# One layer of a hybrid encoder on 8 cores: where the weight splits, the scan's first block and the sliding rows' split stand

### What does this kernel compute?

```python
n = rmsnorm(h, norm_mix_g[l])
proj = n @ w_in[l]                       # 2048 -> 5664
qkv_dn, z_dn, b_f, b_b, a_f, a_b, q_sw, k_sw, v_sw = split_proj(proj)
qkv_dn = short_conv(qkv_dn, conv_w[l])   # 5 taps, SiLU
y_dn = bidir_gated_deltanet(qkv_dn, z_dn, ...)   # 8 heads of 128, chunks of 64
y_sw = window_gqa(q_sw, k_sw, v_sw, attn_sink[l], bias_win)  # |i-j| <= 128
h = h + jnp.concatenate([y_dn, y_sw], axis=-1) @ w_out[l]
h = h + memory_cross_attn(rmsnorm(h, norm_x_g[l]), rmsnorm(mem, norm_mem_g[l]), ...)
f = rmsnorm(h, norm_ffn_g[l])
h = h + (jax.nn.silu(f @ w_gate[l]) * (f @ w_up[l])) @ w_down[l]   # D_FF 5632
return rmsnorm(h, norm_final_g)
```

```python
v_new = u_c - jnp.einsum('bhck,bhkv->bhcv', w_c, state)
o_c = jnp.einsum('bhck,bhkv->bhcv', q_c, state) + jnp.einsum('bhcs,bhsv->bhcv', a_c, v_new)
state = state * gl_c[..., None, None] + jnp.einsum('bhck,bhcv->bhkv', k_c, v_new)
```

### Which lines change?

In period 0 the events "hi" and "lo" leave their fixed slots: one pair stands at the start of slot 0 and one ahead of every fourth piece, for the tile two further on. The event "u0", the copy of the first chunk's values into `zb` that the scan's first product reads, moves from the head of slot 0 of period i+1 to the head of slot 22 of period i. The split of the sliding rows moves from slots 12 to 19 of period 7 to slots 0 to 7 of period 8, the two loads of these rows from between the tiles of z to behind the tiles 1 and 5 of q, and six instead of four tiles of `skv` are loaded ahead of `mem`, whose load waits for the whole split.

```diff
--- before.py
+++ after.py
@@ -251,9 +251,13 @@
         if i == 0 and s == SLOTS - 1:
             out.append(("rsw", 0))
         fill = [("dn", (i + 1) * 2 * KD + e) for e in range(2 * KD) if FILL_SLOTS[e] == s] if i < H - 1 else []
+        if i == 0 and s == 0:
+            out += [("hi", N_DN + KD // 2 + LEAD), ("lo", N_DN + KD // 2 + LEAD)]
         if s == 0:
-            out += ([("u0", 0)] if i else []) + fill[:1]
+            out += fill[:1]
             fill = fill[1:]
+        if i < H and s == 22:
+            out.append(("u0", i))
         if i >= 1 and s < len(SCAN):
             out.append(SCAN[s])
         if 1 <= i < H and s == 0:
@@ -263,20 +267,22 @@
                 out.append((kind, e))
         if i < H - 1 and s in (21, 22):
             out.append(("raw", 2 * (i + 1) + s - 21))
-        if i < H - 1:
+        if 0 < i < H - 1:
             out += [(kind, N_DN + (i + 1) * KD // 2 + at[s]) for kind, at in (("hi", HI_SLOTS), ("lo", LO_SLOTS)) if s in at]
-        out += fill
+        for piece in fill:
+            if i == 0 and piece[1] % 4 == 0:
+                out += [("hi", N_DN + piece[1] // 4 + LEAD), ("lo", N_DN + piece[1] // 4 + LEAD)]
+            out.append(piece)
         if i == H - 1:
             if s == KD:
                 out.append(("zev", 0))
             out.append(("z", s) if s < KD else ("q", s - KD))
             if s == 2:
                 out.append(("zout", 0))
-            if 12 <= s < 20:
-                out.append(("xs", s - 12))
         if i == H:
             if s < 8:
                 out.append(("q", 8 + s))
+                out.append(("xs", s))
             if s == 5:
                 out.append(("kva", 0))
             if s == 8:
@@ -1099,9 +1105,9 @@
                     dve.scalar_tensor_tensor(B["zb"][rows, e % 2, :], ps[7][rows, 0:P], B["neg"][rows, e // 2, h:h + 1],
                                              B["vt"][rows, hp, e // 2, :], ALU.mult, ALU.add).then_inc(S("z"), 1)
                 elif kind == "u0":
-                    dve.wait_ge(S("vt"), h + 1)
+                    dve.wait_ge(S("vt"), e + 1)
                     dve.wait_ge(S("zeroed"), 1)
-                    dve.tensor_copy(B["zb"][0:OWN, 0, :], B["vt"][0:OWN, hp, 0, :]).then_inc(S("z"), 1)
+                    dve.tensor_copy(B["zb"][0:OWN, 0, :], B["vt"][0:OWN, e % 2, 0, :]).then_inc(S("z"), 1)
                 elif kind == "sn":
                     s, sb_ = B["St"][:, h, 0, :], B["St"][:, h, 1, :]
                     selb = cst[:, C_SELB + e:C_SELB + e + 1]
@@ -1764,19 +1770,20 @@
         sp.wait_ge(S("mm_done"), N_Z)
         for n in range(4, KD):
             w_load(sp, N_Z + n, a["w_z"][n])
-            if n in (7, 11):
-                q = n // 4 - 1
+        for n in range(KD):
+            w_load(sp, N_Q + n, a["w_q"][n])
+            if n in (1, 5):
+                q = n // 4
                 sp.dma_start(XS["xs_raw"][:, 8 * q:8 * q + 8, :], a["xs"][:, 8 * q:8 * q + 8, :]).then_inc(S(f"x_in{q}"), 16)
-        plain(N_Q, KD, "w_q")
         sp.wait_ge(S("kn"), H)
         sp.dma_start(bias[:, :, :], a["bias"]).then_inc(S("bias_in"), 16)
         sp.dma_start(wmask[:, :], a["wmask"]).then_inc(S("bias_in"), 16)
-        for n in range(4):
+        for n in range(6):
             w_load(sp, N_SKV + n, a["w_skv"][n])
         sp.wait_ge(S("xs_lo"), KD)
         for q in range(2):
             sp.dma_start(MM["mem_raw"][:, 8 * q:8 * q + 8, :], a["mem"][:, 8 * q:8 * q + 8, :]).then_inc(S(f"x_in{q}"), 16)
-        for n in range(4, KD // 2):
+        for n in range(6, KD // 2):
             w_load(sp, N_SKV + n, a["w_skv"][n])
         plain(N_MKV, KD, "w_mkv")
         for n in range(2 * KD):
```

### What does the profiler show before the change?

The page is one execution under the profiler, slowest core; times in us unless marked ns, Lnnn a source line. Parts: engine busy times, 40 slices in busy tenths (PEclk is TensorE's granted clock), DMA queues, the critical chain, the costliest instruction groups (busy, mean ns, idle before and its releaser), DMA issues.

```text
span 1049.9 us, 14345 instructions; the slowest of 8 cores (1031.0 to 1049.9 us)
## 1 busy us (share of the span) xinstructions
PE 895.8 (85%) x5620; PEld 503.0 (48%) x5620; DVE 395.9 (38%) x853; ACT 262.9 (25%) x501; POOL 131.3 (13%) x243
## 2 busy tenths in 40 slices
PE   2999899999999998969899998998777677777774
PEld 2777677777777763359778333332122121111221
DVE  5964757667786665636664011000000000000001
ACT  5544243353534524322444011100000000000001
POOL 5611111122111211020900000000000000000000
PEclk9878788999999999989999876888999999999999
DMA  8522122222222329892739999999999999999996
GB/s 258 191 62 61 61 61 73 64 77 61 77 80 72 96 76 322 263 314 82 233 109 300 323 335 336 328 345 325 338 331 332 335 330 335 335 329 337 324 344 200
DMA packets 67108, 232.43 MB, mean 221 GB/s; under 512 B 9312, under 2 KB 9568, under 8 KB 66016
## 3 DMA queue, kind: packets, MB, share of 16 engines
q1 hardware_dynamic: 67040, 231.51, 68.0%
HBM read 230.95 MB, written 0.52 MB: 220 GB/s over the span
## 4 chain that ended last, share of the span: by engine, by line
PE 56%; DMA 34%; DVE 5%; ACT 3%; issue 2%; POOL 0%; SPq 0%; ACTq 0%
PE ps L580 13%; DMA w_more<-w_down 11%; PE ps L588 9%; DMA w_more<-w_g 9%; DMA w_more<-w_up 9%; PE ps L591 6%; PE ps L589 6%; PE ps L656 3%; PE ps L765 2%; DMA w_raw<-w_down 2%; PE ps L771 1%; PE ps L756 1%; DMA w_raw<-w_z 1%; DMA w_raw<-w_skv 1%; PE ps L615 1%
## 5 line engine op out<-in xcount | busy, mean ns | idle before, releaser
L580 PE MATMUL ps<-w_more,n 128*64 128x512 f32 x592 | 160.1, 648 | 38.1 <-DMA w_more<-w_up 21.7
L588 PE MATMUL ps<-xhl,w_hi 128*128 128x512 f32 x256 | 128.5, 502 | 22.6 <-DVE w_lo L562 22.4
L580 PE MATMUL ps<-w_more,hid 128*64 128x512 f32 x304 | 82.9, 632 | 33.2 <-DMA w_more<-w_down 32.8
L580 PEld LDWEIGHTS ps<-w_more,n 128*64 128x64 f32 x592 | 36.2, 142 | 152.7 <-DMA w_more<-w_up 59.7
L562 DVE TENSOR_TENSOR w_lo<-w_raw,w_hi 128x768 fp32r<-128x768 f32 (+1 forms) x81 | 88.9, 1097 | 49.8 <-ACT w_hi L555 49.1
L591 PE MATMUL ps<-xhl,w_lo 128*128 128x512 f32 x256 | 106.5, 416 | 0.0
L589 PE MATMUL ps<-xhl,w_hi 128*128 128x512 f32 x256 | 106.4, 416 | 0.0
L555 ACT ACTIVATE w_hi<-w_raw 128x768 fp32r<-128x768 f32 (+1 forms) x81 | 71.7, 886 | 45.0 <-PE ps L615 16.0
L1722 DVE TENSOR_SCALAR usb<-ps,st 128x512 f32<-128x512 f32 x11 | 8.3, 751 | 195.4 <-PE ps L580 195.4
L1632 ACT ACTIVATE gT<-ps 128x256 f32<-128x256 f32 x11 | 4.2, 383 | 279.3 <-PE ps L1516 279.3
L588 PEld LDWEIGHTS ps<-xhl,w_hi 128*128 128x128 f32 x256 | 51.9, 203 | 39.3 <-issue 26.5
(11 more groups left out here) (333 smaller groups left out, 1514.1 us busy)
## 6 DMA issues: line engine op xcount, KB each, us to landing
w_more<-w_down SPq DMA_DIRECT2D x76, 512.0 KB, 18.8
w_more<-w_up SPq DMA_DIRECT2D x73, 512.0 KB, 18.9
w_more<-w_g SPq DMA_DIRECT2D x70, 512.0 KB, 19.0
w_raw<-w_dn SPq DMA_DIRECT2D x64, 384.0 KB, 3.4
w_more<-w_out SPq DMA_DIRECT2D x26, 512.0 KB, 10.8
w_raw<-w_g SPq DMA_DIRECT2D x18, 512.0 KB, 19.0
w_raw<-w_z SPq DMA_DIRECT2D x16, 512.0 KB, 8.2
w_raw<-w_q SPq DMA_DIRECT2D x16, 512.0 KB, 5.8
```

Source lines behind the costliest of these rows:

```text
L580: ins = pe.matmul(ps[bank][half_rows[half], :], x_half, sides[:, half], start=start, stop=stop)
L588: pe.matmul(o, wh, h_, start=start and clears, stop=False, skip_group_check=skip)
```

### How fast was the old version?

| | |
|---|---|
| time, runs | 1040.86 and 1093.43 us, median 1067.14 |
| the profiled execution's own time | 1051.67 us |
| its span (slowest core, core 0) | 1049.9 us; the other cores 1031.0 to 1046.9 |
| granted TensorE clock, share of full | 0.92 on core 0, 0.926 to 0.973 on the others |
| TensorE matmul busy | 895.8 us (85%) |
| TensorE weight load busy | 503.0 us (48%) |
| VectorE busy | 395.9 us (38%) |
| ScalarE busy | 262.9 us (25%) |
| GpSimd busy | 131.3 us (13%) |
| read from memory | 230.95 MB, 220 GB/s over the span |
| chain that ended last | PE 56%, DMA 34%, DVE 5%, ACT 3%, issue 2% |

### What was predicted before the run?

TensorE's one list of events was taken to bound the kernel up to about 480 us, DMA transfers behind 650 us. From undisturbed 1041 to 1052 us, -10.5 - 1.5 + 1.0 = -11 us gave 1034 us, range 1019 to 1050 us.

### What happened to the run time?

The edit saved 0.87% of the run time.

The changed kernel took 1040.12 us (median of 43 runs, 1027.52 to 1082.57), the kernel before 1051.29 us (42 runs, 1036.86 to 1096.07). The ratio is 0.9913 with an interval of 0.9882 to 0.9944: 0.0087 x 1051 = 9.1 us faster, at least 5.9 and at most 12.4. The times of both kernels stand in two groups, with a few longer ones behind them: 1036.9 to 1042.2 us (18 runs) and 1050.3 to 1054.4 us (16) before, 1027.5 to 1031.6 us (18) and 1036.1 to 1047.0 us (21) after, and the profile before is of the upper group (1051.67 us), the one after of the lower (1028.78 us).

What follows compares the result with a forecast made beforehand.

Steps and rivals of the forecast that it cites:

- The time of 1034 us: Whole kernel: 11 us taken off undisturbed times of 1041 to 1052 us, range 1019 to 1050 us.
- The frame: Whole kernel: TensorE bounds up to about 480 us, DMA behind 650 us; a microsecond saved early moves the tail about one.
- The copies: Start of each scan: TensorE's waits for copy "u0", 12.1 us, mostly go; about 10.5 us kept.
- The splits of period 0: Period 0: splits follow TensorE's progress; 1.5 us counted of 4.0 us of waits for a low part.
- The sliding rows: Periods 7 and 8: same bytes still limit; 16 splits among the last period's scan steps charged 1 us.
- The 8 us that TensorE waits for ScalarE: Period 7 and first half of period 8: 8.3 us of waiting, behind a late skv tile, stay.
- The strongest way to end slower: Last scan: splits lengthen its chain by 8 us, memory tokens load some 20 us later, kernel ends at about 1058 us.

### Why was the prediction right in the total and wrong in its terms?

**The main cause of the outcome** lies at one place, the boundary between period 0 and period 1. VectorE walks its list in order, and there 3.8 us of work for a much later attention stood ahead of a copy of 0.22 us that the scan's first product needs, and ahead of the low part of a weight tile. TensorE stood still for 4.9 us, and behind that its matmul took 0.63 instead of 0.39 us. The stage from head 1 to head 2 fell from 49.9 to 43.8 us, 6.1 of the 13.2 us by which the first matmul of the sliding attention's projection (skv) came earlier. The stage ahead of it gave 3.4 us, the five behind it 0.8 us together, the last stretch 3.7 us. With the copies alone moved early the stage took 46.4 us, with the splits alone 49.5 us, with both 43.8 us.

- **The time of 1034 us** was the 11 us taken off about 1045 us, which the working does not give; the middle of the 1041 to 1052 us that it names would give 1035.5. The median before was 1051.29 us, since more than half of the runs took over 1050 us, and with 11 us off that is 1040 us, the 1040.12 us measured.

- **The frame** (up to about 480 us TensorE's short waits, behind 650 us a fixed stretch of transfers, so a microsecond saved early is one at the end) was right in both traces: the skv mark moved 13.2 us, and the stretch from the last skv matmul to the end was 546.2 and 544.4 us.

- **The copies**: of the 12.1 us that TensorE waited for them I kept 10.5. This term was mis-sized, by about a factor of two. With the copies alone moved the kernel took 0.9955 of its time, 4.7 us less. The 4.9 us at the first boundary gave 3.5 us with the copies alone (49.9 to 46.4 us), since 1.8 us of waiting for a low part came in its place and the clock still fell on six of eight cores. The 5.3 us at the five middle boundaries gave 0.8 us: the sentence that the second piece still needs the raw values was in the prediction, but I took 1.6 us off for all seven boundaries where 4.2 us of other waits (for the raw values and for the scan's next step) appeared at those five alone. With only head 0's copy moved the five middle stages took 216.8 us, with all moved 216.0 us, and that is what the five middle copies are worth while the clock holds. On 8 of 30 cores with these copies in their old place the clock fell once behind such a wait, and the five stages took 218.3 to 218.5 us; with them moved it fell on none of 30.

- **The splits of period 0**: I gave 1.5 us, out of 4.0 us of waits for a low part. That reading was wrong: 2.1 of the 4.0 us stand at 30.5 us, ahead of period 0, where no split was moved; in period 0 it was 1.9 us on the slowest core and 2.5 us on others. With them alone moved the kernel took 0.9968 of its time, 3.4 us less. The stage of period 0 took 50.8, 49.5, 48.6 and 49.8 us in the four kernels without them and 47.4, 47.4, 47.2 and 46.1 us in the four with them, means of 49.7 and 47.0: 2.7 us. The term was too small, and its mechanism was not the one that I had: the low part's wait went and others came (1.7 and 1.1 us), 3.5 us before and 3.6 us after on one core. What differs is the clock. Over the 30 cores of each kind that stood at the full clock when the stage began, the granted clock in it was 0.84 to 1.00 with a median of 0.91 in the old order and 0.93 to 1.00 with a median of 0.96 in the new one, and cores that kept 1.00 took 45.7 and 45.8 us in the old order (two cores) and 45.6 us in the new (eight). Why the clock falls less with the waits of 1.7 and 1.1 us than with that of 2.5 us is not shown by a run of its own. And the splits do something that I had not seen at all: they put one low part ahead of the block of work at the end of period 0, which frees another 2.6 us (46.4 to 43.8 us) once the copy is out of the way.

- **The sliding rows** (their split moved from period 7 to period 8, with their loads): I charged 1 us for their splits among the last scan's steps and held that period 7 is limited by bytes. The step failed in its sign. With this part, the copies and the splits of period 0 moved, the stretch from head 7 to the first skv matmul took 72.0 us (cores 70.0 to 74.3), with the rows' part undone 75.3 us, or 74.6 us without two cores of a low clock (72.7 to 77.1). With this part alone moved it took 74.5 us against 75.7 us before, less than the cores' spread. The splits had kept VectorE at 10.6 to 10.9 of 12 us in period 7; without them it was 6.9 to 8.7, and from 407 to 420 us the transfers, which depend on how soon TensorE frees the buffers, ran at 289 to 325 instead of 237 to 278 GB/s. The stretch was limited by both. That the splits did it and not the order of the rows' loads is shown: with the loads alone put back the stretch took 72.4 us. That it goes through VectorE and the buffers is read from the traces and was not tried by itself. The 8 us that TensorE waits for ScalarE, which waits for a late skv tile, did stay (8.2 us in a core of the kernel before, 7.5 in the same core after).

- **The clock** had no term. Before, six cores show a granted clock of 0.93 in the stage from head 1 to head 2 and two 0.77; after, all eight show 1.00. The waits in the stage fell by 4.0 us on core 5 (5.9 to 1.9), its stage by 6.4 (50.2 to 43.8): the rest, 2.4 us, is the clock. That the wait took it is shown by the kernels side by side. Of the cores that stood at the full clock when the stage began, all 22 with the wait of 4.9 us had 0.93 in it, and all 22 without it and without the wait for the low part had 1.00. The 16 with the wait of 1.8 us for the low part in its place had 1.00, 0.96 or 0.93, and took 44.8, 46.4 and 47.8 us.

- **The strongest way to end slower** did not happen. The load of the memory tokens was issued 69.9 us behind the mark of head 7 instead of 60.0, which is the same time from the start, and TensorE waited for them no longer than before: one wait of 1.9 us in both kernels.

So one term that was about 5 us too large and three that were too small, missing or of the wrong sign made a sum of 11 us; 9.1 us (5.9 to 12.4) were measured. That the total came out is luck in good part: the errors happened to cancel. The mark of the first skv matmul moved by more, 13.2 us, and by 12.5 us without the two cores that had a low clock before. Among the 18 quickest runs of each kernel the median fell from 1041.0 to 1028.9 us, by 12.1 us, which is near that; between 1050.3 and 1054.4 us before and 1036.1 and 1047.0 us after it fell from 1052.4 to 1041.5 us, by 10.9 us. The runs don't tell what makes the two groups, and so not why the ratio over all of them gives 9.1 us.

### What carries over to other kernels?

A wait that a profile names is, as long as the clock holds, an upper bound of what its removal gives: look up what the waiting engine needs next, and when that is ready. Seven waits of 1.1 to 4.9 us behaved in two ways here, and only the one with 3.8 us of foreign work ahead of its releaser was worth its length and more, through the clock, and that only once the low part behind it was out of the way too. Where engines walk one list in order, look for blocks of work for later stages that stand ahead of something short and urgent. And when a stretch is called limited by transfers, check whether transfers wait for buffers: 237 to 278 GB/s where 289 to 325 can be had were, as the traces read, transfers that waited for TensorE. And where a stage got faster, look at the granted clock beside the waits: in period 0 the waits kept their sum, and the stage fell by 2.7 us.

### What did the runs show of the hardware?

- A wait of 4.9 us of TensorE lowered the clock so that the same matmul took 0.63 instead of 0.39 us, and the mean over the next 50 us was 0.93, on all 22 cores that stood at the full clock when it began. With a wait of 1.8 us in its place it was 1.00 on 6 of 16 cores, 0.96 on 8 and 0.93 on 2, at the same waits: 44.8, 46.4 and 47.8 us for the same work. The five waits of 1.1 us at the middle boundaries left it at 1.00 on 22 of 30 cores and cost 1.6 us through it on the other 8.
- With all eight cores loading weights, a core moved 328 to 334 GB/s between 700 and 950 us, and this differed by 1 to 2% between profiled executions, which makes 5 us or more of a tail of 545 us: as much as the largest of the three parts of this change gave alone. The Trainium skill, "HBM Reference", Specifications, gives about 358 GB/s a core as its share; the traces show 7 to 8% less, and the measurement decides.
